# First half of the slots gathered into four half-filled banks, with two experts' gate/up products between the rows of the second half

### What is the reference?

```python
t = h.reshape(b * l, d)                                   # 256 tokens x 1024
group_probs = softmax(t @ router_group_w + router_group_b)
g_idx, g_prob = argmax(group_probs), max(group_probs)
exp_logits = einsum("td,gde->tge", t, router_expert_w) + router_expert_b
sel_logits = take_along_axis(exp_logits, g_idx[:, None, None], axis=1)[:, 0]
top_logit, top_idx = lax.top_k(sel_logits, 2)
top_w = softmax(top_logit) * g_prob[:, None]
...
for gi in range(4):                                       # 8 experts in each group
    hid = silu(einsum("td,edf->tef", t, expert_w_gate[gi])) * einsum("td,edf->tef", t, expert_w_up[gi])
    hid = hid * combine[:, gi, :, None]
    y = y + einsum("tef,efd->td", hid, expert_w_down[gi])
```

### What was edited?

The 512 slots are handled in two halves. The one-hot matrices are built for slots 0 to 255 first. TensorE gathers those for all eight feature rows, two rows to a bank, and ScalarE (rows 0, 1, 4, 5) and VectorE (rows 2, 3, 6, 7) evacuate them. The other 256 slots are gathered in four groups of two rows, and the gate/up products of expert 0 stand after the first of these groups, those of expert 1 after the third. Block (5, up) is issued behind the two blocks of expert 6 that expert 0 frees, once all evacuations are through. VectorE computes the token weights behind all of its evacuations, ScalarE's exponential and its change of function table stand behind all of its own, and the rows of places and shares come after the first gate. Expert 1's window is copied into `pair`'s padding.

```diff
@@ -532,6 +532,7 @@
         pair = place("pair", [P, KD, PAIRS + SEQ], 79616)
         y_in_pad = place("y_in_pad", [P, KD, PAIRS + SEQ], 79616, F32R)
         spare = place("spare", [P, 2, D // 2], 79616)
+        xw_second = pair[:, :, PAIRS + 2 * WIN:PAIRS + 3 * WIN]
         ident_r = place("ident_r", [P, P], 19712, F32R)
         sum1, mean1, sq1 = (tiny(1) for _ in range(3))
         res_hi = place("res_hi", [P, TT, D], 79616 + 12288, F32R)
...
@@ -606,6 +607,19 @@
                 narrow()
 
         NW = SEQ // WIN
+        FIRST = 8 * WIN
+
+        def first_slots(k):
+
+            return PM[:, k // 2, FIRST * (k % 2):FIRST * (k % 2) + FIRST]
+
+        def other_slots(k):
+
+            return (PG[:, 3, :] if k < 2 else PM[:, k // 2 - 1, :])[:, FIRST * (k % 2):FIRST * (k % 2) + FIRST]
+
+        def by_scalar(k):
+
+            return k % 4 < 2
 
         gate_upT, result = PG[:, 2, 0:SEQ].rearrange("p (j n) -> p j n", j=2), PG[:, 3, :]
         last_result = PG[:, 0, :]
...
@@ -689,13 +703,14 @@
             expert_load(5, 0, 5)
             sp.wait_ge(s_logit, TT + 1)
             expert_load(4, 2, 4)
-            sp.wait_ge(s_xga, KD // 2)
-            sp.wait_ge(s_xgv, KD // 2)
-            expert_load(5, 1, 5)
             for e in range(NU, NE):
                 sp.wait_ge(s_guse, 2 * (e - NU) + 2)
                 for kind in range(2):
                     expert_load(e, kind, e % NU)
+                if e == NU:
+                    sp.wait_ge(s_xga, KD)
+                    sp.wait_ge(s_xgv, KD)
+                    expert_load(NU - 1, 1, NU - 1)
                 if e > NU:
                     sp.wait_ge(s_duse, e - NU)
                     expert_load(e - 1, 2, (e - 1) % NU)
...
@@ -818,26 +833,32 @@
             pool.wait_ge(s_xgv, KD // 2)
             pool.wait_ge(s_pad, 1)
 
-            def window(at, i2):
-                pool.tensor_copy(xw[i2][:, :, :], pair[:, :, bass.ds(at, WIN)]).then_inc(s_win, 1)
+            def window(at, dst):
+                pool.tensor_copy(dst, pair[:, :, bass.ds(at, WIN)]).then_inc(s_win, 1)
+
+            def others_in():
+                pool.wait_ge(s_xga, KD)
+                pool.wait_ge(s_xgv, KD)
 
             def begins(e):
                 return pool.value_load(offi[0:1, e:e + 1] if isinstance(e, int) else offi[0:1, bass.ds(e, 1)], min_val=0, max_val=PAIRS)
 
             def narrow():
-                window(begins(1), 1)
+                window(begins(1), xw_second)
+                others_in()
                 with pool.Fori(0, NE // 2 - 1) as r:
                     for u in range(2):
                         e = 2 * r + 2 + u
                         pool.wait_ge(s_guse, 2 * (e - 1))
-                        window(begins(e), u)
+                        window(begins(e), xw[u][:, :, :])
 
             def wide():
+                others_in()
                 with pool.Fori(0, NE) as e:
                     at = begins(e)
...
@@ -1264,13 +1285,17 @@
             centred(1)
             rows_hi(1)
             act.preload_act_table_set("exp_and_others")
-            for k in range(0, KD, 2):
-                act.wait_ge(s_xg, k + 1)
-                act.activation(pair[:, k, 0:PAIRS], PM[:, k % 4, :], ACT.Identity, scale=lncol[:, 2, k:k + 1],
-                               bias=lncol[:, 3, k:k + 1]).then_inc(s_xga, 1)
-                if k == 0:
-                    act.wait_ge(s_scalar, 1)
-                    act.activation(e5, d5, ACT.Exp).then_inc(s_answer, 1)
+
+            def features_in(k, c, src, count):
+                act.wait_ge(s_xg, count)
+                act.activation(pair[:, k, c], src, ACT.Identity, scale=lncol[:, 2, k:k + 1], bias=lncol[:, 3, k:k + 1]).then_inc(s_xga, 1)
+
+            for k in filter(by_scalar, range(KD)):
+                features_in(k, slice(0, FIRST), first_slots(k), k // 2 + 1)
+            for k in filter(by_scalar, range(KD)):
+                features_in(k, slice(FIRST, PAIRS), other_slots(k), KH + k // 2 + 1)
+            act.wait_ge(s_scalar, 1)
+            act.activation(e5, d5, ACT.Exp).then_inc(s_answer, 1)
             act.preload_act_table_set("silu_and_others")
 
             def sums_out(i2):
...
@@ -1301,8 +1326,6 @@
                         tokens_hi(NE - 1)
                     act.wait_ge(s_guse, 2 * e + 2)
                     sums_out(e % 2)
-                    if e == 0:
-                        rows_out()
                     if e > 0:
                         act.wait_ge(s_slotw, e)
                         act.wait_ge(s_duse, e)
@@ -1311,6 +1334,8 @@
                     if e > 1:
                         act.wait_ge(s_hm, e - 1)
                     gate(e % 2)
+                    if e == 0:
+                        rows_out()
                 act.wait_ge(s_slotw, NE)
                 act.wait_ge(s_duse, NE)
                 act.activation(last_y[:, 0, :], last_result, ACT.Copy, scale=slotw[(NE - 1) % 2]).then_inc(s_yhi, 1)
...
@@ -1872,9 +1897,13 @@
             slotpos = PG[:, 1, 0:2 * NE].rearrange("p (t n) -> p t n", t=TT)
             step(dve.tensor_tensor(of_two, M1M2, slotpos.unsqueeze(1).to_broadcast([P, 2, TT, NE]), ALU.mult))
             step(dve.tensor_reduce(pos, of_two, AX.X, ALU.add))
+
+            def picks(t, c):
+                step(dve.tensor_scalar(pick2[:, t, c], con("slots")[:, c], pos[:, 1, t, :], None, ALU.is_equal))
+                dve.scalar_tensor_tensor(pick[:, t, c], con("slots")[:, c], pos[:, 0, t, :], pick2[:, t, c], ALU.is_equal, ALU.add).then_inc(s_P, 1)
+
             for t in range(TT):
-                step(dve.tensor_scalar(pick2[:, t, :], con("slots"), pos[:, 1, t, :], None, ALU.is_equal))
-                dve.scalar_tensor_tensor(pick[:, t, :], con("slots"), pos[:, 0, t, :], pick2[:, t, :], ALU.is_equal, ALU.add).then_inc(s_P, 1)
+                picks(t, slice(0, FIRST))
 
             rows_lo(1)
             dve.wait_ge(s_rank, 2)
@@ -1882,12 +1911,23 @@
             step(dve.tensor_reduce(cmax, PG[:, 2, NE:2 * NE], AX.X, ALU.max))
             step(dve.tensor_copy(offi[0:1, 0:NE], off[0:1, :]))
             dve.tensor_copy(offi[0:1, NE:NE + 1], cmax[0:1, :]).then_inc(s_off, 1)
+            for t in range(TT):
+                picks(t, slice(FIRST, PAIRS))
+
+            def features_out(k, c, src, count):
+                dve.wait_ge(s_xg, count)
+                dve.tensor_scalar(pair[:, k, c], src, lncol[:, 2, k:k + 1], lncol[:, 3, k:k + 1], ALU.mult, ALU.add).then_inc(s_xgv, 1)
+
+            for k in (2, 3, 6, 7):
+                features_out(k, slice(0, FIRST), first_slots(k), k // 2 + 1)
             each = [P, SEQ // WIN, NE]
             slot1 = con("slot1").unsqueeze(2).to_broadcast(each)
             within = above[:, 0:SEQ // WIN * NE].rearrange("p (w n) -> p w n", n=NE)
             step(dve.tensor_tensor(within, PG[:, 2, NE:2 * NE].unsqueeze(1).to_broadcast(each), slot1, ALU.is_ge))
             step(dve.tensor_tensor(slot_at[:, :, :], off.unsqueeze(1).to_broadcast(each), slot1, ALU.add))
             step(dve.tensor_tensor(slot_at[:, :, :], slot_at[:, :, :], within, ALU.mult))
+            for k in (2, 3, 6, 7):
+                features_out(k, slice(FIRST, PAIRS), other_slots(k), KH + k // 2 + 1)
             step(dve.tensor_scalar(of_token[:, :, 0:2].rearrange("p t (i n) -> p i t n", n=1), pos, 1.0, None, ALU.add))
 
             step(dve.tensor_reduce(gmax, groups, AX.X, ALU.max))
...
@@ -1895,26 +1935,17 @@
             step(dve.tensor_tensor(of_two, M1M2, experts.unsqueeze(1).to_broadcast([P, 2, TT, NE]), ALU.mult))
             step(dve.tensor_reduce(top, of_two, AX.X, ALU.add))
             dve.tensor_tensor(d5[:, :, GROUPS:5], top[:, 1, :, :], top[:, 0, :, :], ALU.subtract).then_inc(s_scalar, 1)
-
-            def features_out(k):
-                dve.wait_ge(s_xg, k + 1)
-                dve.tensor_scalar(pair[:, k, 0:PAIRS], PM[:, k % 4, :], lncol[:, 2, k:k + 1], lncol[:, 3, k:k + 1],
-                                  ALU.mult, ALU.add).then_inc(s_xgv, 1)
-
-            features_out(1)
             dve.wait_ge(s_answer, 1)
             step(dve.tensor_reduce(gsum, e5[:, :, 0:GROUPS], AX.X, ALU.add))
             step(dve.scalar_tensor_tensor(w1, e5[:, :, GROUPS:5], 1.0, gsum, ALU.add, ALU.mult))
             step(dve.reciprocal(w1, w1))
             step(dve.tensor_tensor(w2, w1, e5[:, :, GROUPS:5], ALU.mult))
-            features_out(3)
+
             def diagonals(t):
                 dve.tensor_tensor(diag[t][:, :, :], con("ident").unsqueeze(1).to_broadcast([P, 4, P]),
                                   of_token[:, t, :].unsqueeze(2).to_broadcast([P, 4, P]), ALU.mult).then_inc(s_diag, 1)
 
             diagonals(0)
-            features_out(5)
-            features_out(7)
             diagonals(1)
 
             def tokens_whole(t):
...
@@ -2618,12 +2649,11 @@
             keep_warm(1, con("ident"), con("slots"))
             keep_warm(3, con("ident"), con("ident"))
 
```

(75 more changed lines are left out.)

### Where does the old version spend its time?

The page is one execution under the profiler, slowest core; times in us unless marked ns, Lnnn a source line. Parts: engine busy times, 40 slices in busy tenths (PEclk is TensorE's granted clock), DMA queues, the critical chain, the costliest instruction groups (busy, mean ns, idle before and its releaser), DMA issues.

```text
span 828.6 us, 16218 instructions
## 1 busy us (share of the span) xinstructions
PE 769.8 (93%) x6678; PEld 646.5 (78%) x6678; DVE 486.1 (59%) x842; ACT 375.4 (45%) x572; POOL 55.0 (7%) x94
## 2 busy tenths in 40 slices
PE   7999999999999999999999999999999787686876
PEld 6999998999999998999998999899855443343432
DVE  4555667767766778857764344487875423324245
ACT  4555764554554556467553554464432212111123
POOL 2300041000000000200111000000010000000000
PEclk9999999999999999999999999999999988888789
DMA  9964362555555654534343132459989999999992
GB/s 301 293 206 138 117 191 77 202 179 175 202 168 187 203 170 136 198 108 153 121 136 100 56 103 102 153 163 403 420 330 421 420 421 419 421 420 420 420 418 84
DMA packets 89027, 193.82 MB, mean 234 GB/s; under 512 B 3630, under 2 KB 69521, under 8 KB 76546
## 3 DMA queue, kind: packets, MB, share of 16 engines
q1 hardware_dynamic: 86640, 186.66, 60.8%
q0 software_dynamic: 1888, 4.61, 1.8%
q10 hardware_dynamic: 434, 1.62, 0.5%
HBM read 191.83 MB, written 1.05 MB: 233 GB/s over the span
## 4 chain that ended last, share of the span: by engine, by line
PE 72%; DMA 18%; DVE 5%; ACT 2%; issue 1%; SPq 1%; DVEq 0%; ACTq 0%
DMA expert_w<-in_expert_w_up 17%; PE PG L2045 15%; PE PG L2047 14%; PE PG L2046 14%; PE PG L2654 3%; PE PM L2045 3%; PE PM L2047 3%; PE PM L2046 3%; PE PM L2684 2%; PE PM L2505 1%; ACT whi L853 1%; PE PG L2676 1%; SPq L679 1%; DMA raw<-in_moba_w_qkv 1%; PE PM L2130 1%
## 5 line engine op out<-in xcount | busy, mean ns | idle before, releaser
L2045 PE MATMUL PG<-hT_hi,whi 128*128 128x256 f32 (+1 forms) x816 | 235.5, 289 | 1.5 <-DVE hT_lo L1382 1.4
L2047 PE MATMUL PG<-hT_hi,wlo 128*128 128x256 f32 (+1 forms) x816 | 230.4, 282 | 0.0
L2046 PE MATMUL PG<-hT_lo,whi 128*128 128x256 f32 (+1 forms) x816 | 230.3, 282 | 0.0
L1364 DVE TENSOR_TENSOR wlo<-raw,whi 128x2048 fp32r<-128x2048 f32 x73 | 167.2, 2290 | 66.7 <-ACT whi L853 66.5
L2045 PEld LDWEIGHTS PG<-hT_hi,whi 128*128 128x128 f32 x816 | 153.8, 189 | 7.9 <-issue 4.6
L2047 PEld LDWEIGHTS PG<-hT_hi,wlo 128*128 128x128 f32 x816 | 154.1, 189 | 0.0
L2046 PEld LDWEIGHTS PG<-hT_lo,whi 128*128 128x128 f32 x816 | 153.6, 188 | 0.2
L853 ACT ACTIVATE whi<-raw 128x2048 fp32r<-128x2048 f32 x73 | 139.4, 1910 | 22.3 <-PE PG L2047 19.9
L2654 PE MATMUL PG<-expert_w,xw 128*32 128x256 f32 x992 | 75.4, 455 | 38.5 <-DMA expert_w<-in_expert_w_up 38.5
L2654 PEld LDWEIGHTS PG<-expert_w,xw 128*32 128x32 f32 x992 | 37.0, 126 | 61.6 <-issue 50.4
L1956 DVE SCALAR_TENSOR_TENSOR y_lo<-PG,small,y_hi 128x512 fp32r<-128x512 f32 x16 | 12.0, 750 | 97.5 <-ACT y_hi L1283 97.5
(11 more groups left out here) (529 smaller groups left out, 1339.2 us busy)
## 6 DMA issues: line engine op xcount, KB each, us to landing
expert_w<-in_expert_w_gate SPq DMA_DIRECT2D x32, 1024.0 KB, 26.6
expert_w<-in_expert_w_up SPq DMA_DIRECT2D x32, 1024.0 KB, 26.8
expert_w<-in_expert_w_down SPq DMA_DIRECT2D x32, 1024.0 KB, 26.8
raw<-in_ffn_w_up SPq DMA_DIRECT2D x22, 1024.0 KB, 5.0
raw<-in_w_in SPq DMA_DIRECT2D x22, 1024.0 KB, 5.0
raw<-in_moba_w_qkv SPq DMA_DIRECT2D x12, 1024.0 KB, 5.8
raw<-in_ffn_w_down SPq DMA_DIRECT2D x11, 1024.0 KB, 4.8
raw<-in_moba_w_o SPq DMA_DIRECT2D x4, 1024.0 KB, 5.1
```

What stands on the lines that cost most here:

```text
L1364: dve.tensor_tensor(lo_of(n), raw[:, n % R, :], hi_of(n).bitcast(F32), ALU.subtract).then_inc(s_lo, 1)
L2045: pe.matmul(dst, lh, rh, start=start, stop=False, **kw)
L2046: pe.matmul(dst, lh, rl, start=False, stop=False, **kw)
L2047: return pe.matmul(dst, ll, rh, start=False, stop=stop, **kw)
```

### How fast was the old version?

| what | us |
|---|---|
| time, median of 3 runs (lowest to highest) | 826.84 (826.57 to 828.23) |
| the profiled execution: its own time | 830.34 |
| the profiled execution: its span | 828.6 |
| TensorE busy, share of the span | 769.8, 93% |
| transfers of expert weights on the chain that ended last, share of the span | 18% |
| one gather product, 512 columns (32 of them) | 0.41 (one starts every 0.24 to 0.25) |
| one evacuation of 512 slots: ScalarE, VectorE | 0.78, 0.81 |
| last gather product ends | 604.05 |
| gate/up products of expert 0: start to end | 603.98 to 606.12 |
| gate/up products of expert 1: start to end | 608.38 to 610.31 |
| expert 0's marks of slots (`hits`) start; its `hot` ends | 609.57; 611.24 |
| gate/up products of expert 2 start | 611.71 |
| last gate/up products of expert 31 end | 808.40 |

### Did it help?

The edit cost 1.0% of the run time.

The changed kernel takes 835.81 us (median of 4, 835.01 to 837.26) against 826.85 us for the kernel before beside it: a ratio of 1.0100, 95% interval 1.0088 to 1.0113, so 9.0 us slower. I had forecast 826.0 us. The two profiled executions, 836.22 and 830.34 us, lie only 5.9 us apart, because the one of before is 3.5 us above its own median; sizes are taken from the medians, and the profiles say where the time lies.

What follows compares the result with a forecast made beforehand. The weight stream, 420 GB/s, was taken as the bound. Queue losses of 1.0, 1.0 and 1.6 us sum to 3.6 against 4.3 before, a gain of about 0.8 us: 826.0 us, range 823.8 to 828.2.

Steps and rivals of the forecast that it cites:

- The weight queue sets the end: In this stage the weight stream moves 420 GB/s and TensorE only follows; the change is worth the queue idle time removed.
- Gathering 256 slots of eight rows costs as much as 512 of four, about 3.8 us: First gather, from 594.3 us: half the slots for twice the rows was to take the same time, about 3.8 us.
- Expert 0's products at 601.4, the next block at 607.4, the queue at full rate again 1.9 us later: Expert 0's products end at 601.4 instead of 606.1; block after expert 6's first waits until 607.4, flows from 609.3: 1.0 us lost.
- What stands behind the last evacuations: Row products end about 611.7, expert 2's products start near 617 instead of 611.7; the queue loses 1.6 us before expert 8's blocks.
- the 619 I had summed: Expert 8's blocks leave at 619 us; the queue, fed until 619.3, flows again at 620.9.
- my 3.6: Total queue time lost in the changed kernel, in us, against 4.3 before.
- The named way to the other side: VectorE's chain behind the last evacuations runs 2 to 3 us longer; queue dry for 4 us near 620, kernel 828.8 us.

### Why was the prediction wrong?

The main cause is the length of the gather, the one-hot products that bring each slot its token. Their stationary operand (the weights) is every eighth element of the split tokens. Loading it takes 0.34 us, and a new product started every 0.24 us, with 256 columns as with 512. Halving the columns and doubling the products therefore doubled the gather, from 7.7 us of products (32 x 0.24) to 15.9 us. Two runs show it. In the kernel before, splitting the products alone cost 5.5 us. In the changed kernel, reading neighbouring elements as weights, with every count, size and wait the same (the feature rows come out in the wrong order), took it from 835.8 to 827.6 us. A control showed that this reading by itself does nothing for the kernel before (827.3 against 827.7 us).

Point by point:

- **The weight queue sets the end: right.** It moves 420 GB/s without a pause from 630 us on in both kernels. Lost queue time rose from 4.4 to 12.5 us, 8.1 us, against 9.0 us measured; the rest was not found. In six of the seven kernels set beside the one before, the extra time lost in the queue and the extra time of the kernel agree to within 1.6 us. The seventh, the kernel before with its split tokens stored row by row, is by its median 2 us slower than its queue explains, though the one execution that was profiled (829.7 us) isn't.
- **"Gathering 256 slots of eight rows costs as much as 512 of four, about 3.8 us": this is the step that failed.** It measured 7.7 us. The forecast let half the columns cost half. I took the spacing of 0.117 us of the dense layers' 256-column products, whose weights lie side by side, and overlooked that the gather's loads in the same profile took longer. Both rows were in the trace of before, the dense layers' first (189 ns in the mean, against a median of 332 ns):

```profile
L2045 PEld LDWEIGHTS PG<-hT_hi,whi 128*128 128x128 f32 x816 | 153.8, 189 | 7.9 <-issue 4.6
L2624 PEld LDWEIGHTS PM<-pick,X_hi x16: 312/332/343, 594.4 to 603.2; 128*128 128x128 f32 x16
```

- **Expert 0's products at 601.4, the next block at 607.4, the queue at full rate again 1.9 us later: right in mechanism, wrong by this one term.** Measured were 605.3 and 614.4. With neighbouring weights they were 600.9 and about 607.
- **What stands behind the last evacuations (token weights, exponential, table load) costs something: right, and what it costs the queue undersized.** I put expert 2's products at 617. They began at 625.6 behind the long gather, and with neighbouring weights at 617.7, near the forecast; but there the queue lost 3.9 us from 616 to 624, where I had 1.6. Moving the token weights ahead of the last evacuations took the changed kernel to 832.2 us, about 4 us less. So the two causes are the doubled gather and, behind it, this order. They don't simply add: with a short gather the kernel is level with the one before, in spite of the order.
- **A term that I left out: the clock.** With TensorE idle from 613.4 to 617.9, the granted clock fell to 0.50 at about 616 and stayed there to 622, and the four row products took 3.53 us instead of 1.93. With neighbouring weights it idled from 606 to 610.5; the row products took 3.48 us, and expert 2's gate/up products, at 0.50 again, 3.48 instead of 1.93. That is 3.1 us on the way to expert 8's blocks, which left at 621.2 instead of the 619 I had summed. The queue lost 5.9 us in all there instead of my 3.6, and even with the gather as short as I had assumed the kernel was no faster. That the clock is the reason is worked out from these rows; no run took it away with the short gather in place. With the token weights early TensorE never paused that long, and the clock stayed at 1.00.

The named way to the other side, VectorE's chain being 2 to 3 us longer, was not what happened: 4.6 us pass from the last evacuation (614.4) to the row products (619.0), where I had summed 4.3, and 7 us of extra delay lie ahead of them.

That a strided read is slow for the weight load is also what the Trainium skill has in "SBUF — State Buffer", section "Door 1: The DMA port swizzle": accesses within one 16-byte line run at full bandwidth, and each that crosses into a new line pays. Elements eight floats apart are 32 bytes apart, so each read crosses; the 338 against 192 ns agree, but no run here tried another stride, so where the penalty begins isn't shown. And "TensorE: Matmul & The Clock Gate", section "Back-to-back issue gap", says that in a stream of loads and products the spacing is set by both; here 0.24 us at 256 and at 512 columns with the slow load, and 0.12 and 0.23 us with the fast one.

### What carries over to other kernels?

Before a matmul is cut into more and narrower ones, look at its LDWEIGHTS row: where the load of the weights sets the spacing, narrower products are not cheaper, only more. Take the spacing from the same operands, not from another line with the same number of columns, since a strided stationary operand can cost twice as much as a packed one (0.24 against 0.12 us a product here, at 256 columns). And when work is moved to start a stream earlier, add up every later release of the stream as well: here expert 6's first blocks left 0.8 us earlier, its third block 12 us later and expert 8's 14 us later.

### What did the hardware show that I had not expected?

- The load of 128 weights takes 0.19 us from neighbouring elements and 0.34 us from every eighth, and in an unbroken run products with such weights start every 0.12 and 0.24 us at 256 columns.
- Storing 1024 float32 elements transposed, so that each goes 128 elements behind the one before it, cost ScalarE 1.99 us instead of 1.06 and VectorE 2.03 us instead of 1.22. With that store, both kernels started the gather late (597.5 instead of 593.6 us and 595.5 instead of 594.4).
- In a pause of TensorE of some 4.5 us (613.4 to 617.9) the granted clock fell to 0.50, the 1.2 GHz level, and stayed there from 616 to 622 us; the four row products in that stretch took 3.53 us instead of 1.93.
